# Turning the probabilities of a head before the scores of the head two ahead, in a three-layer transformer kernel

**Profile.** One profiled execution on the slowest core, in us unless ns is written; L12 is line 12 of the kernel. 1 busy time (PEld: TensorE's weight loads), 2 busy tenths in 40 slices (PEclk: granted clock), 3 DMA queues, 4 the chain that ended last, 5 costly groups with the idle time before them and its releaser, 6 DMA issues.

```text
span 2101.7 us, 24233 instructions
## 1 busy us (share of the span) xinstructions
PE 1988.4 (95%) x9028; PEld 1643.5 (78%) x9028; DVE 864.3 (41%) x1217; ACT 307.3 (15%) x596; POOL 1284.2 (61%) x831
## 2 busy tenths in 40 slices
PE   7889989999998999999899999988898989999998
PEld 6778778888876778787788888876677778888886
DVE  3458272243348411265352343356557941000234
ACT  1048120000012100254300000030321130000001
POOL 5488566667765556664576667756452455666675
PEclk9989999999999999789999999999998999999999
DMA  5310233333332323111233323322221132333332
GB/s 204 121 41 1 90 92 99 99 91 100 94 105 70 88 73 100 50 36 56 80 106 94 100 93 98 100 90 80 73 75 56 52 99 81 100 94 96 100 92 78
DMA packets 53407, 181.28 MB, mean 86 GB/s; under 512 B 6552, under 2 KB 9290, under 8 KB 53210
## 3 DMA queue, kind: packets, MB, share of 16 engines
q1 hardware_dynamic: 46512, 165.17, 25.7%
q10 hardware_dynamic: 6826, 15.11, 2.2%
HBM read 176.56 MB, written 3.70 MB: 86 GB/s over the span
## 4 chain that ended last, share of the span: by engine, by line
PE 85%; DVE 10%; POOL 2%; ACT 2%; issue 1%; DMA 0%; POOLq 0%; DVEq 0%
PE PS L569 81%; PE PS L713 2%; DVE X L1331 1%; POOL WL L481 1%; PE PS L765 1%; DVE X L1332 1%; POOL WH L478 1%; DVE X L1293 1%; DVE STL L1548 1%; DVE X L1393 0%; DVE XTL L1322 0%; DVE X L1276 0%; ACT PTH L1704 0%; ACT HT L1756 0%; DVE OT L1577 0%
## 5 line engine op out<-in xcount | busy, mean ns | idle before, releaser
L478 POOL TENSOR_SCALAR WH<-RW 128x1024 fp32r<-128x1024 f32 x303 | 361.1, 1192 | 709.0 <-PE PS L569 669.5
L481 POOL TENSOR_TENSOR WL<-RW,WH 128x1024 fp32r<-128x1024 f32 x303 | 771.8, 2547 | 25.3
L569 PE MATMUL PS<-XTH,WH 128*128 128x512 f32 x1168 | 464.3, 398 | 15.5 <-ACT HT L1756 11.8
L569 PE MATMUL PS<-XTL,WH 128*128 128x512 f32 x1168 | 460.7, 394 | 0.0
L569 PE MATMUL PS<-XTH,WL 128*128 128x512 f32 x1168 | 459.8, 394 | 0.0
L569 PEld LDWEIGHTS PS<-XTH,WH 128*128 128x128 f32 x1168 | 223.3, 191 | 65.6 <-ACT HT L1756 13.3
L569 PE MATMUL PS<-WL,HSH 128*128 128x512 f32 x688 | 267.6, 390 | 2.1 <-POOL WL L481 2.1
L569 PE MATMUL PS<-WH,HSL 128*128 128x512 f32 x688 | 267.8, 389 | 0.0
L569 PE MATMUL PS<-WH,HSH 128*128 128x512 f32 x688 | 267.7, 389 | 0.0
L569 PEld LDWEIGHTS PS<-XTH,WL 128*128 128x128 f32 x1168 | 222.9, 191 | 47.7
L569 PEld LDWEIGHTS PS<-XTL,WH 128*128 128x128 f32 x1168 | 223.5, 191 | 45.2
(11 more groups left out here) (308 smaller groups left out, 2321.5 us busy)
## 6 DMA issues: line engine op xcount, KB each, us to landing
RW<-stream SPq DMA_DIRECT2D x303, 512.0 KB, 3.6
BC<-gate_rows SPq DMA_DIRECT2D x16, 256.0 KB, 3.2
G<-gain_rows ACTq DMA_DIRECT2D x5, 512.0 KB, 3.8
XS<-xt ACTq DMA_DIRECT2D x4, 512.0 KB, 8.1
X<-x ACTq DMA_DIRECT2D x1, 2048.0 KB, 9.9
G<-bias_vecs ACTq DMA_DIRECT2D x4, 512.0 KB, 5.3
out<-X SPq DMA_DIRECT2D x4, 512.0 KB, 2.6
bias_rows<-QM ACTq DMA_DIRECT2D x1, 1536.0 KB, 7.0
```

What stands on the lines that cost most here:

```text
L478: pool.tensor_scalar(WH[:, j % WS, :], RW[:, j % RAW, :], 1.0, 1.0, ALU.mult, ALU.mult).then_inc(hi_split, 1)
L481: pool.tensor_tensor(WL[:, j % WS, :], RW[:, j % RAW, :], WH[:, j % WS, :].bitcast(F32), ALU.subtract).then_inc(lo_split, 1)
L569: return pe.matmul(o, a, b, start=start, stop=stop)
```

**Starting point.**

| what | value |
|---|---|
| time, median of 3 runs (lowest to highest) | 2100.09 us (2098.9 to 2100.33) |
| the profiled execution: its own time / its span | 2103.5 us / 2101.7 us |
| PE busy, of the span | 1988.4 us, 95% |
| VectorE / ScalarE / GpSimd busy | 864.3 / 307.3 / 1284.2 us |
| chain that ended last: PE / VectorE | 85% / 10% |
| granted clock of PE, mean | 0.959 of full |
| first turn and last of MLA (8 heads) | starts at 143.18 and 184.29 us |
| MLA: from one turn to the next | 5.45 us (168.09 to 173.54) |
| SWA: from one turn to the next | 3.87 us (197.22 to 201.09) |
| SWA: turn to ScalarE's copy, to VectorE's low part | 1.02 us, 2.00 us (197.22, 198.24, 199.22) |
| SWA: low part / four masks / GpSimd's normalising | 1.07 / 1.5 / 1.73 us |
| fox: from one turn to the next, full clock | 6.65 us (924.81 to 931.46) |
| fox: first turn, and last with a qk behind it | starts at 876.68 and 976.17 us |
| turn of 10 blocks, at either clock | 1.1 to 1.28 us, 2.15 us |
| granted clock 158 to 186, 186 to 212 us | 1.00, 1.00; PE busy 25.74 of 28, 25.18 of 26 us |
| granted clock 143 to 158, 876 to 905, 945 to 960 us | 0.70, 0.62, 0.69 |

**Computes.**

```python
def _fox_attend(q, k, v, log_f):
...
        s = jnp.einsum('bqhd,bkhd->bhqk', q_b, k, preferred_element_type=jnp.float32) * (d ** -0.5)
        s = s + cq_b[..., :, None] - ck[:, :, None, :]
        s = jnp.where(kpos[None, :] <= qpos[:, None], s, NEG_INF)
        w = jax.nn.softmax(s, axis=-1).astype(v.dtype)
        return jnp.einsum('bhqk,bkhd->bqhd', w, v)
...
```

**Change tried.** In each of three `attend` loops the step that deals with the turned probabilities of head h moves to the front. On PE, `turn(h)` now stands ahead of `qk(h+2)`. On VectorE, `probs_lo(h)` stands ahead of `mask(h+2)`, `sums(h+1)` and `out_lo(h-2)`. On ScalarE, `probs_hi(h)` stands ahead of `out_hi(h-2)`. GpSimd's order, all instructions and all waits stay as they are.

```diff
@@ tensor
                 for h in range(first, last + 1):
+                    turn(h)
                     if h + 2 <= last:
                         qk(h + 2)
-                    turn(h)
                     if h > first:
                         pv(h - 1)
@@ vector
                 for h in range(first, last + 1):
+                    probs_lo(h)
                     if h + 2 <= last:
                         mask(h + 2)
                         exp_bias(h + 2)
@@
                         sums(h + 1)
                     if h >= first + 2:
                         out_lo(h - 2)
-                    probs_lo(h)
@@ scalar
                 for h in range(first, last + 1):
+                    probs_hi(h)
                     if h >= first + 2:
                         out_hi(h - 2)
-                    probs_hi(h)
                     if h + 2 <= last:
                         exps(h + 2)
```

**After the run.** The kernel now needs 3.3% more time.

The kernel takes 2169.9 us (median of 4 runs, 2169.12 to 2175.71) against 2100.2 us before: a ratio of 1.0333, 95% interval 1.0319 to 1.0348, slower. The profiled execution's own time is 2175.71 us at a span of 2173.9 us, 72.2 us above the span of the profiled execution of before.

The account below looks back on a forecast made before the run. PE was taken to bound the attention heads before, a closed loop after; MLA 17, SWA 25 and fox 13 us less about 5 gave +50, about +90 at the lower clock; expecting a mixture, 2162 us, 8 in 10 between 2138 and 2192.

Parts of the forecast that it names:

- one loop per kind of head: Attention, turn to turn at full clock: fox 8.6 us against 6.65, SWA about 7.0 against 3.87, MLA 7.8 against 5.45.
- MLA and window heads in total: First layer's attention at full clock: MLA 7 x 2.4 = 17 us, SWA 8 x 3.1 = 25 us lost.
- the mis-sized term: Fox heads: 13 x 8.6 = 112 us against 99.5 between first turn and last with scores behind it, 13 us lost.
- The prediction's sum at full clock: Both attentions: MLA 17, SWA 25 and fox 13 us, less about 5 for earlier first turns, gives +50 us.
- the earlier starts: Both attentions: each first turn comes before a score step, which takes about 5 us off the loss.
- +90 us for the lower level throughout: Attention with PE's clock at its lower level: estimated 9 us per MLA, 7.8 per SWA, 10.6 per fox head.
- a mixture: Attention: expected between full clock (+50 us) and lower level (about +90 us), denser MLA and fox heads partly lower.
- The rival: Attention: low part in time for pv, masks and sums hidden, few us saved, near 2096 us; faster 0.02, same 0.02.

**Why the prediction was right.**

**The cause, and what showed it.** A loss was forecast and a loss was measured: 2162 us predicted, 2138 to 2192 the range, 2169.9 us measured. The main cause is that the reciprocal sums of head h+1, and with them GpSimd's normalising, now come after the turn of head h, its two copies and the masks of head h+2, and just before the turn of head h+1, so that all of them form one loop. Before, PE did a turn, values and a set of scores meanwhile. PE's matmuls waited for GpSimd's normalising 44.5 us in the two attentions. With the sums alone moved ahead of the masks, and nothing else of the change undone, the kernel took 2144.4 us instead of 2169.9, and a window head 5.22 us instead of 6.88. With ScalarE's share of the normalising moved ahead of the exponentials too, it took 2132.7 us, and an MLA head 5.7 us instead of 7.94. Opening this loop gives back 26 of the 70 us and not all of them, because other loops of nearly the same length stand behind it (below).

**The loop lengths.** The prediction added up one loop per kind of head, from turn to turn. With the turn at full clock: forget-gate heads 8.6 us predicted, 8.43 measured; window heads 7.0 and 6.88; MLA (full causal) heads 7.8 and 7.94 (158.22 to 166.16 us). Adding row durations along a chain gave each within 0.2 us. In the window and MLA heads measured, PE's scores and values ran at the lower clock (granted 0.57 and 0.58 from turn to turn), which does not lengthen these loops, since of PE's work they hold only the turn.

**MLA and window heads in total.** 17 and 25 us predicted at full clock, 17.7 and 27.5 measured. What the window heads lost beyond 25 us fits four turns at the lower clock, 7 blocks in 1.7 instead of 1 us.

**The forget-gate heads: the mis-sized term.** The prediction had "13 x 8.6 = 112 against 99.5", which is 13 us. Measured were 23.6 us over the same 13 heads, and 6.4 more over the last two, which it left out. It compared a full-clock loop with a measured stretch of before in which some heads ran at the lower clock already. Full clock to full clock, 13 x (8.43 - 6.65) is 23.1 us. At the lower clock and around its changes the 13 heads of before lost 99.5 - 13 x 6.65 = 13.0 us, those of after 123.1 - 13 x 8.43 = 13.5 us: the clock took as much from both, and the loop took the difference.

**The total, and the luck in it.** The prediction's sum at full clock was +50 us, and it added about 12 us for heads at the lower clock: +62, against +69.7 measured. By the timelines, the measured loops, the last two forget-gate heads and the earlier starts (3.6 us won, 5 predicted) make 67 of the 72 us between the profiled executions. The net share of the clock is by the same reckoning, an estimate, about 4 us, most of it in the window heads. So the 12 us that the prediction put down to the clock stood in for most of the 17 us that it had missed in the forget-gate heads. The direction and the loops were right by working; that the total came so near is in part luck.

**The clock.** The prediction's +90 us for the lower level throughout was the outer case, "a mixture" the forecast. The granted clock was 0.67 from 140 to 200 us, 0.70 from 200 to 260 and 0.77 from 920 to 1020, so a mixture it was. The loss is there at full clock, so the clock isn't its cause. For heads at the lower level the prediction had 9 us for MLA, 7.8 for window and 10.6 for forget-gate heads. MLA took 8.7 to 9.1 and window heads 7.4 to 8.1 with the turn at that level, but forget-gate heads wholly at it took 11.8 us, against 9.3 before (where the level rose inside the head, granted 0.68): there the masks wait for the scores, so the loop is turn, scores, masks, normalising, which the prediction did not add up. The Trainium skill's page "TensorE: Matmul & The Clock Gate", section "What's actually happening", has just two rates, 1.2 and 2.4 GHz. The trace agrees: the turn of ten blocks takes 1.28 to 1.31 us or 2.33 to 2.40 us, and values between them where a change falls inside it (1.43 us at 183.02, granted 0.65 in its first 0.5 us and 1.00 after).

**The rival.** "The engines slip past each other so that masks and sums stay hidden", 2096 us, did not happen. In this kernel every engine takes its work in the order of its own loop, and the traces show what that does: in the run with the sums moved ahead of the masks a turn was over at 953.44 us, but ScalarE copied it only at 955.02, behind the exponentials of another head. First turns did come earlier, 2.3 us in the first attention and 3.5 us in the second (counted from the attention's start).

**What the prediction didn't see.** Two more loops lie closely under the one it found. In the forget-gate heads the exponentials stand ahead of ScalarE's copy and wait for all masks: 7.93 us, which showed once the sums were moved. And PE's order alone closes a loop through the scores: with it alone changed, a forget-gate head took 8.1 to 8.3 us and the kernel 2147.1 us. With VectorE's and ScalarE's alone it took 2224.5 us, since the scores then wait for late masks and the turn waits behind the scores. So the parts of the change don't add: the price belongs to loops that an order closes. With the low part put behind sums and masks, the turn still first on PE, it took 2120.9 us, 0.8% above before, with 7.4 us per forget-gate head, which is the loop of turn, scores, masks and low part. No order tried gets rid of these last 17 us, and how the 70 us divide among loops that stand so close is not a number that the runs give.

**What to carry to other kernels.**

In a software pipeline over engines with fixed orders, write down for each engine what stands ahead of the instruction that the next engine waits for, close the loop from one head to the next, and add its durations. The period is at least the longest such loop and at least the busiest engine's work. When one loop is opened, look for the next one before forecasting the gain, and compare like clock with like clock. An order that must change on several engines is judged as a whole, because half of it can cost more than all of it: here 123 us against 70.

**What the runs showed of the hardware.**

Two tiny VectorE operations took three times as long beside GpSimd. The gate bias (128x4, both inputs in SBUF) took 165 ns in all its 16 instances before, none of which overlapped GpSimd's work. With the sums ahead of the masks its first operation (L1225) falls in GpSimd's normalising (950.02 to 952.07 us in the head shown above). Its line reads

```profile
L1225 DVE TENSOR_TENSOR NB<-MN,CTOK x16: 164/165/166, 863.5 to 976.7; 128x4 f32<-128x4 f32 x16
```

before, and with the sums ahead:

```profile
L1225 DVE TENSOR_TENSOR NB<-MN,CTOK x16: 165/508/520, 892.7 to 1013.7; 128x4 f32<-128x4 f32 x16
```

The columns are least, median and most. Of the 16 instances, the 12 beside GpSimd's normalising took 0.50 to 0.52 us, the others 0.17 to 0.27. The second operation (L1226) took 0.55 us in the 8 instances that fell beside the operand splitting that follows (L486), and 0.17 us in the other 8. The masks, with one input from PSUM and one from SBUF, took 0.66 to 0.69 us for 512 columns in either run, beside GpSimd or not. The Trainium skill's page "SBUF — State Buffer", section "Who interferes with whom", says that a VectorE instruction with two SBUF inputs contends with a GpSimd instruction that reads SBUF, and one with at most one SBUF input, outside VectorE's 2-port modes, does not. The trace agrees: 0.51 against 0.17 us for the first kind, no difference for the second. The operation lies in the loop of ScalarE's exponentials, so the additional 0.7 us of both operations in the head shown (0.51 and 0.55 instead of 0.165 us each) count there.
